# Triangular inverse of an RWKV-7 chunk: a forward and a backward unit share the products of a level

**Trace summary.** How to read it: one execution, slowest core, us unless ns; L and a number is a source line. 1 busy time by engine, 2 the same in 40 slices (tenths; PEclk the granted TensorE clock), 3 DMA queues, 4 the chain that set the end, 5 groups by cost and what they waited for, 6 DMA issues and landing times.

```text
span 2337.0 us, 32712 instructions
## 1 busy us (share of the span) xinstructions
PE 2179.5 (93%) x13152; PEld 1958.8 (84%) x13152; DVE 1119.6 (48%) x1769; ACT 847.6 (36%) x1378; POOL 161.9 (7%) x150
## 2 busy tenths in 40 slices
PE   5999999898998998999989999898898899899997
PEld 3999989556877887999979999794577888899997
DVE  3334444665555444444444444537556444544444
ACT  4333344343324324333343333433422432443333
POOL 1000012002220000000000000200022200100001
PEclk9999999999999999999989999998989999999999
DMA  7545443241103345333343334431500033332322
GB/s 286 211 179 195 174 175 127 90 170 53 39 37 126 145 169 209 109 137 124 116 163 115 133 134 169 186 127 63 196 3 1 1 126 144 126 107 100 144 103 77
DMA packets 43960, 297.42 MB, mean 127 GB/s; under 512 B 4864, under 2 KB 6208, under 8 KB 14528
## 3 DMA queue, kind: packets, MB, share of 16 engines
q1 hardware_dynamic: 42336, 294.83, 34.2%
q10 hardware_dynamic: 1504, 0.95, 0.1%
HBM read 293.23 MB, written 2.52 MB: 127 GB/s over the span
## 4 chain that ended last, share of the span: by engine, by line
PE 84%; DVE 8%; ACT 3%; issue 2%; DVEq 1%; DMA 1%; ACTq 1%; POOLq 0%
PE ps L455 21%; PE ps L457 21%; PE ps L456 21%; PE ps L796 3%; PE ps L941 3%; PE ps L860 2%; PE ps L498 2%; PE ps L724 1%; DVE w_lo L1262 1%; PE ps L802 1%; DVE big L1522 1%; ACT tmp L993 1%; DMA ring<-wstream 1%; PE ps L779 1%; PE ps L693 1%
## 5 line engine op out<-in xcount | busy, mean ns | idle before, releaser
L1262 DVE TENSOR_TENSOR w_lo<-ring,w_hi 128x1024 fp32r<-128x1024 f32 (+3 forms) x408 | 456.4, 1120 | 809.2 <-ACT w_hi L1012 808.8
L1012 ACT ACTIVATE w_hi<-ring 128x1024 fp32r<-128x1024 f32 (+3 forms) x408 | 395.4, 970 | 764.4 <-PE ps L457 761.7
L455 PE MATMUL ps<-hA_hi,w_hi 128*128 128x384 f32 x1776 | 609.9, 343 | 27.7 <-DVE hA_lo L1248 16.0
L456 PE MATMUL ps<-hA_lo,w_hi 128*128 128x384 f32 x1776 | 603.1, 340 | 0.0
L457 PE MATMUL ps<-hA_hi,w_lo 128*128 128x384 f32 x1776 | 602.7, 339 | 0.0
L455 PEld LDWEIGHTS ps<-hA_hi,w_hi 128*128 128x128 f32 x1776 | 338.2, 190 | 45.9 <-issue 36.7
L456 PEld LDWEIGHTS ps<-hA_lo,w_hi 128*128 128x128 f32 x1776 | 338.6, 191 | 0.3
L457 PEld LDWEIGHTS ps<-hA_hi,w_lo 128*128 128x128 f32 x1776 | 338.2, 190 | 0.0
L455 PE MATMUL ps<-hid_hi,w_hi 128*128 128x384 f32 x704 | 237.0, 337 | 0.0
L457 PE MATMUL ps<-hid_hi,w_lo 128*128 128x384 f32 x704 | 236.9, 336 | 0.0
L456 PE MATMUL ps<-hid_lo,w_hi 128*128 128x384 f32 x704 | 236.9, 336 | 0.0
(11 more groups left out here) (235 smaller groups left out, 2472.0 us busy)
## 6 DMA issues: line engine op xcount, KB each, us to landing
ring<-wstream SPq DMA_DIRECT2D x224, 1024.0 KB, 4.8
ring<-wstream SPq DMA_DIRECT2D x64, 704.0 KB, 4.1
small<-small_d SPq DMA_DIRECT2D x2, 3976.0 KB, 13.9
const<-const_d SPq DMA_DIRECT2D x1, 1992.0 KB, 8.7
x<-x_d SPq DMA_DIRECT2D x1, 1536.0 KB, 14.8
out_y<-x SPq DMA_DIRECT2D x1, 1536.0 KB, 5.1
const<-const_d SPq DMA_DIRECT2D x1, 450.0 KB, 3.6
out_k<-big ACTq DMA_DIRECT2D x2, 128.0 KB, 2.4
```

The source lines that it names most:

```text
L455: mm(out, stat_[0], mov[0], start=start, stop=False)
L456: mm(out, stat_[0], mov[1], start=False, stop=False)
L1012: A(w_hi[:, m % 2, 0:c1 - c0], ring[:, slot, c0:c1], ACT.Copy).then_inc(hi_ready.sem, 1)
L1262: v.tensor_tensor(w_lo[:, m % 2, 0:c1 - c0], ring[:, slot, c0:c1], w_hi[:, m % 2, 0:c1 - c0], ALU.subtract).then_inc(split_ready.sem, 1)
```

**Starting point.**

| | us |
|---|---|
| median of 3 executions | 2342.08 (2335.43 to 2342.38) |
| profiled execution | 2338.83 |
| its span in the trace | 2337.0 |
| busy: PE, DVE, ACT, POOL | 2179.5, 1119.6, 847.6, 161.9 |

**Computes.**

```python
def _rwkv_scan(r, w, k, v, kk, a, s0, reverse):
    def step(S, inp):
        r_t, w_t, k_t, v_t, kk_t, a_t = inp
        sa = jnp.einsum('bhvk,bhk->bhv', S, kk_t)
        S = (S * w_t[:, :, None, :] - sa[..., None] * (kk_t * a_t)[:, :, None, :]
             + v_t[..., None] * k_t[:, :, None, :])
        return S, jnp.einsum('bhvk,bhk->bhv', S, r_t)
```

**Change tried.** A forward unit and the backward unit of the same head share one 128x128 product. `Nm` now holds four matrices instead of eight, each with the forward unit's blocks in the odd block columns and the backward unit's in the even ones. `T` and `Tt` keep eight. The moving operand of the product is picked by block of width w = 2^m: the even blocks of columns from the forward unit's T, the odd ones from the backward unit's (`own`). From the transposes the other blocks are picked (`other`, into a new `Qt`). The groups now hold two heads in both directions (`GROUPS`).

- PE: two products instead of four in steps 1 and 4; four transposes of T per group also at level 1; two transposes instead of four at level 0.
- ACT: copies of 256 columns; at level 6 the whole transpose (512 columns) goes to Tt. At level 1 there is now a copy of the transposes too.
- DVE: T and Tt are updated over 256 columns; level 0's mask covers half of the columns; at level 0 one addition per group instead of two.
- POOL: masks over half of the columns, still two operations per level, with one signal for both; and new, two copies of the unit matrix into halves of T once per round (`eye_ready`).
- Order: `running_sums` moves from level 3 to level 1, `decays` from after levels 3 and 4 to after 1 and 2, `value_factors` to levels 2 and 3, `key_factors` stay at 4 and 5 and now give `factors_ready`. PE's level 0 waits for the masks of both directions.

```diff
+GROUPS = [[2 * g, 2 * g + 1, 4 + 2 * g, 5 + 2 * g] for g in range(2)]
...
+        X, Qt, Nm = view(big, 6144, 4, P), view(big, 6656, 4, P), view(big, 7168, 2, 4, P)
+        def own(at, w, n):
+            return bass.AP(T.tensor, T.offset + at * P, [T.ap[0], [2 * w, n * 64 // w], [4 * P + w, 2], [1, w]])
+        def other(grp, w):
+            v = ps[:, 6 + grp, :]
+            return bass.AP(v.tensor, v.offset, [v.ap[0], [2 * w, 128 // w], [2 * P + w, 2], [1, w]])
+        def own_even(at):
+            return bass.AP(T.tensor, T.offset + at * P, [T.ap[0], [P, 2], [2, 64], [4 * P + 1, 2]])
+        def turned(at, n):
+            return bass.AP(Tt.tensor, Tt.offset + at * P, [Tt.ap[0], [P, n], [4 * P + 64, 2], [1, 64]])
+        def blocks(ap, w):
+            return ap.rearrange("p (k h c) -> p k h c", h=2, c=w)
...
-                                    last = mm(ps[:, 2 + grp, q * P:(q + 1) * P], Nm[:, m % 2, u, :],
-                                              T[:, u, :], start=True, stop=True)
+                                    last = mm(out, Nm[:, m % 2, j, :], own(j, 1 << m, 1), start=True, stop=True)
                             last.then_inc(inv_psum.sem, 1)
-                            if m >= 2:
+                            if m:
                                 for q in range(4):
                                     last = nc.tensor.transpose(ps[:, 6 + grp, q * P:(q + 1) * P],
-                                                               T[:, 4 * grp + q, :], ident)
+                                                               T[:, GROUPS[grp][(q + 2) % 4], :], ident)
...
+                            if rd < 2:
+                                running_sums(rd + 1)
...
-                        if m == 3 and rd < 2:
-                            running_sums(rd + 1)
...
                                 if m < LEVELS - 1:
-                                    last = mm(ps[:, 2 + grp, q * P:(q + 1) * P], Tt[:, u, :], X[:, u, :],
+                                    last = mm(out, Qt[:, j, :], X[:, j, :], start=True, stop=True)
                                 else:
-                                    last = mm(ps[:, 6 + grp, q * P:(q + 1) * P], X[:, u, :], Tt[:, u, :],
+                                    last = mm(out, X[:, j, :], turned(j, 1), start=True, stop=True)
...
+                            if m < LEVELS - 1:
+                                A(blocks(Qt[:, sl, :].rearrange("p a b -> p (a b)"), 1 << m), other(grp, 1 << m),
                                   ACT.Copy).then_inc(tt_ready.sem, 1)
-                        if rd < 2 and m in (3, 4):
-                            decays(rd + 1, (m - 3,))
...
+                        if rd < 2 and m in (1, 2):
+                            decays(rd + 1, (m - 1,))
...
-                            v.tensor_tensor(Nm[:, 0, u - 3:u + 1, :], G[:, u - 3:u + 1, 2, :],
-                                            bcast(C(f"level{d}", P)[:, 0, :], 4), ALU.mult
+                            half = lambda ap: ap.rearrange("p j (k h) -> p j k h", h=2)[:, :, :, 1 - d]
+                            v.tensor_tensor(half(Nm[:, 0, :, :]), half(G[:, u - 3:u + 1, 2, :]),
+                                            half(bcast(C(f"level{d}", P)[:, 0, :], 4)), ALU.mult
...
-                                v.tensor_tensor(T[:, sl, :], T[:, sl, :], pv(2 + grp), ALU.add
+                                v.tensor_tensor(own(2 * grp, 1 << m, 2), own(2 * grp, 1 << m, 2),
+                                                blocks(done, 1 << m), ALU.add).then_inc(t_ready.sem, 1)
...
-                            if rd < 2 and (m, grp) in ((4, 1), (5, 1)):
+                            if rd < 2 and grp == 1 and m in (2, 3):
+                                value_factors(rd + 1, m - 2)
+                            if rd < 2 and grp == 1 and m in (4, 5):
                                 key_factors(rd + 1, m - 4)
-                            if rd < 2 and (m, grp) in ((5, 0), (6, 0)):
-                                value_factors(rd + 1, m - 5)
...
+                    if rd == 0:
+                        pool.wait_ge(exps_ready.sem, exps_ready.at(layer, 2))
+                    else:
+                        pool.wait_ge(turn_psum.sem, turn_psum.at(layer, lev1(rd - 1, LEVELS - 1, 1)))
+                    for d in range(2):
+                        half = lambda ap: ap.rearrange("p j (k h) -> p j k h", h=2)[:, :, :, 1 - d]
+                        last = g_.tensor_copy(half(T[:, 4 * d:4 * d + 4, :]), half(bcast(ident, 4)))
+                    last.then_inc(eye_ready.sem, 1)
```

More of the change, by code:

```diff
@@ L868, in _ @@
                         pe.wait_ge(t_ready.sem, t_ready.at(layer, lev(rd, LEVELS - 1, grp)))
-                        for q in range(4):
-                            u = 4 * grp + q
-                            last = mm(ps[:, 2 + grp, q * 64:(q + 1) * 64], Tt[:, u, :], Fm[:, u, :],
+                        for q, u in enumerate(GROUPS[grp]):
+                            last = mm(ps[:, 2 + grp, q * 64:(q + 1) * 64], Tt[:, (u + 4) % 8, :], Fm[:, u, :],
                                       start=True, stop=True)
@@ L881, in _ @@
                         pe.wait_ge(u_ready.sem, u_ready.at(layer, 2 * rd + grp + 1))
-                        for u in range(4 * grp, 4 * grp + 4):
+                        for u in GROUPS[grp]:
                             d, p, hh = UNITS[u]
@@ L1709, in _ @@
                 for rd in range(3):
+                    if rd == 0:
+                        pool.wait_ge(exps_ready.sem, exps_ready.at(layer, 2))
+                    else:
+                        pool.wait_ge(turn_psum.sem, turn_psum.at(layer, lev1(rd - 1, LEVELS - 1, 1)))
[3 more added lines that the diff above has]
+                    last.then_inc(eye_ready.sem, 1)
                     for m in range(1, LEVELS):
-                        for grp in range(2):
+                        for d in range(2):
                             if m == 1:
-                                pool.wait_ge(gram_masked.sem, gram_masked.at(layer, 8 * rd + 4 * grp + 4))
-                                if rd == 0:
-                                    pool.wait_ge(exps_ready.sem, exps_ready.at(layer, 2))
-                            if m >= 2:
-                                pool.wait_ge(inv_psum.sem, inv_psum.at(layer, inv_x(rd, m - 2, grp)))
-                                pool.wait_ge(t_ready.sem, t_ready.at(layer, lev(rd, m - 2, grp)))
-                            g_.tensor_tensor(Nm[:, m % 2, 4 * grp:4 * grp + 4, :],
-                                             G[:, 4 * grp:4 * grp + 4, 2, :],
-                                             bcast(C(f"level{grp}", P)[:, m, :], 4), ALU.mult
-                                             ).then_inc(level_masked.sem, 1)
+                                pool.wait_ge(gram_masked.sem, gram_masked.at(layer, 8 * rd + 4 * d + 4))
+                            elif d == 0:
+                                pool.wait_ge(inv_psum.sem, inv_psum.at(layer, inv_x(rd, m - 2, 1)))
+                            half = lambda ap: ap.rearrange("p j (k h c) -> p j k h c", h=2, c=1 << m)[:, :, :, 1 - d]
+                            last = g_.tensor_tensor(half(Nm[:, m % 2, :, :]), half(G[:, 4 * d:4 * d + 4, 2, :]),
+                                                    half(bcast(C(f"level{d}", P)[:, m, :], 4)), ALU.mult)
+                        last.then_inc(level_masked.sem, 1)
                 add_squares(layer, 2)
```

75 lines of the change are left out of this document (35 added, 40 removed).

**Predicted.** PE was taken to bound each level up to step 4, the way through DVE after it. Gains 19.1 + 17.9 + 4.3 + 10.0 + 8.4 - 2.4 + 4 = 61.3 turned 2338.8 into 2277.5; median forecast 2281, range 2264 to 2308.

**After the run.** Faster: a run takes 3.1% less time than it did.

The changed kernel took 2267.70 us (median of 4 runs, 2265.68 to 2273.83), the kernel before 2339.89, measured beside it: ratio 0.969 with an interval of 0.967 to 0.972, so 72 us or 3.1% faster. The forecast was 2281 with 2264 to 2308. The time lies inside the stated range, 13 us under the forecast and 2 us under the working's own range (2270 to 2291). The profiled execution took 2268.87 us against 2338.8 before: 69.9 us less, where the sum of the prediction was 61.3.

A forecast was written before the change was run, and what follows sets the result against it.

The forecast's parts named there:

- model of a level: Plain level: 1.78 us from X to step 4, then 1.28 to the next X; 3.06 against 4.65, gaining 1.59.
- Both main rivals: X's picked operand streams slowly, 2308 us, chance 0.12; short operations cost what 512 columns did, 2295 us, chance 0.13.
- Level 6: Last level of each round: 3.18 us forecast against 4.62, a gain of 1.44 in each of six rounds, 8.6.
- Slower: Rival: the granted clock falls in the levels because PE idles 0.39 us in each; 2364 us, chance 0.05.
- Nothing: Rival: an unseen wait, POOL's mask or the decays, takes a level's 1.6 us back; within 0.3%, chance 0.04.
- The wait behind the copy of f: Levels 2 and 3: value factors delay DVE's copy before the output products, some 0.3 us in four rounds, 1.2 lost.
- The first round's copies: POOL's unit-matrix copies slow DVE's factors before the first round's grams: twice 0.6 us per layer, 2.4 lost, bounds 0 and 5.
- The clock: Level 0 to level 2: PE's shorter wait before level 0 recovers lower-clock time; 4 us taken, bounds 0 and 10.
- that term's 4.3: Level 1 shortens from 1.78 + 2.00 to 1.78 + 1.28 us: 0.72 in each of six rounds, 4.3 gained.
- that new wait: Level 0's transposes wait for both directions' masks; said to cost nothing, as the second direction's mask was the late one anyway.
- The second group of L871: After level 6: starts 0.97 us after the first group instead of 1.32, without value factors between; 0.35 x 4 = 1.4 gained.
- the masks: Level-0 masks on DVE beside POOL: about 1.1 us instead of 1.80, twelve on the chain, 8.4 gained.

**Why the prediction was right, and where its sizes were off.**

**Right, and shown.** The model of a level (records at 0.11, 0.31 from PE to its reader, 0.11 back) gave 3.06 and the trace has 3.05; doubling X and doubling step 4 move a level by 0.90 and 0.50 as it says. These levels are 39 of the 68 us. Both main rivals fell: the records of X stay at 0.11 (0.12 in level 1), ACT's copies take 0.38 and the update 0.42. Level 6 came at 3.22 where 3.18 was forecast. "Slower" needed the lower clock in most of the levels' time; level 1 alone saw it. "Nothing" needed a wait inside the levels; none appeared.

**The wait behind the copy of f: 1.2 forecast, nothing found.** In level 3 of the changed kernel's first round, DVE's copy and the products that need it:

```profile
563.82 0.68 DVE L1571 COPY tmp<-ps 128x512 f32<-128x512 f32 x1
...
564.80 0.85 PEld L861 LDWEIGHTS ps<-big,V 128*64 128x64 f32 x16 [0.17 <-issue]
```

The copy ends at 564.50, PE can use it at 564.61, and its transposes keep it until 564.60. The value factors do delay the copy, by 0.9, but it is just in time, and level 3 is as long in the third round, which has no factors (5.14 and 5.15). The operations of DVE follow each other 0.33 to 0.34 apart when they don't depend on each other, and I had added full durations of 0.42.

**The first round's copies: 2.4 forecast, 0.4 measured.** The step that failed is the price of POOL's copy beside DVE, taken from POOL's masks. The timeline of the changed kernel, POOL and DVE together:

```profile
537.08 0.41 DVE L1506 TENSOR_TENSOR small<-kk,small 64x256 f32<-64x256 f32 x1
537.20 1.11 POOL L1734 COPY big<-const 128x256 f32<-128x256 f32 x2 [161.11 <-ACT pmid L1160]
537.42 0.62 DVE L1506 TENSOR_TENSOR small<-r,small 64x256 f32<-64x256 f32 x1
538.05 0.54 DVE L1506 TENSOR_TENSOR small<-kk,small 64x256 f32<-64x256 f32 x1
538.51 0.42 DVE L1506 TENSOR_TENSOR small<-r,small 64x256 f32<-64x256 f32 x1
```

Two factors take 0.62 and 0.54 instead of 0.41. From the end of the last exponential to the first gram it is 4.13 us instead of 3.90 in both layers: 0.2 per layer, not 1.2.

**The clock: 4 forecast within 0 to 10, 7 to 8 measured.** The count of records from level 0 to level 2 was exceeded by 12.9 us in six rounds before. After, the shortest rounds (1.30 and 4.35, and 0.87 more with the state products) are exceeded by 4.7 in the first profile and 6.3 in the second, so 6.6 to 8.2 came back. Those shortest rounds are 0.24 longer each than the 5.41 that the forecast's count gives (6.13 less 0.72), so 1.4 of that term's 4.3 did not come. A window on a fall that remained, the second round of layer 1 in the changed kernel:

```profile
1704.50:1708.50 4.00, 4.00 (x23) 3.83 (x23) 0.65 (x2) 2.28 (x8) 1.80 (x3) 0.57 0.01 2
```

PE is busy for all of it and gets 23 records done, at a clock near the lower of its two levels; the kernel with POOL's masks later did 44 in 4 us at 1.00 in its level 1. The prediction had PE wait 2.0 us before level 0. Its weight loads there, in the first round and in this one, against 3.32 in the earlier trace rows:

```profile
551.96 0.42 PEld L811 LDWEIGHTS ps<-const,big 128*128 128x128 f32 x4 [2.97 <-DVE big L1538]
...
1703.49 0.42 PEld L811 LDWEIGHTS ps<-const,big 128*128 128x128 f32 x4 [3.94 <-DVE big L1538]
```

It waits 2.97 in four rounds and 3.95 in the last two, because both directions' transposes now stand behind both masks: before, those of the first direction ran between and split the wait. The prediction had priced that new wait at nothing; this is the step of it that was wrong. Taken over the two profiles of the changed kernel and the one with the old order, the clock fell behind all six waits of 3.95 and behind six of the twelve of 2.97. Behind the twelve waits of 2.13 and 2.59 in the two profiles with POOL's masks later it never fell. That the term came out within its bounds and above its middle value is luck, as the wait it was reasoned from is not the one that came.

**The second group of L871 and the masks** came out near the forecast, 2.0 against 1.4 and 8.3 against 8.4, the first for another reason than stated. The weight loads of both groups now run as one:

```profile
576.44 1.87 PEld L882 LDWEIGHTS ps<-tmp,big 128*128 128x128 f32 x16
```

The second group starts 0.89 after the first, not 0.97: the prediction had taken the busy time of eight loads, the last one's end included, for the distance to the ninth. Before, it was 1.32, and 1.05 in the third rounds, which have no value factors; it is 0.89 even in the run that puts these back. Which of the halved operations freed it no run isolates.

The terms in the rounds sum to 68.3 instead of 63.7, 4.6 more. Outside the rounds the profiles gained 1.5, the first rounds' copies included, where the sum had -2.4: 3.9 more. 61.3 + 4.6 + 3.9 = 69.8, against 69.9 between the profiled executions.

**What to carry to other kernels.**

When a chain alternates between engines, write one period as a few segments (issue per record, delay to the reader, operation, delay back), compute it for both groups, and check which engine is late at each join: here that gave a plain level within 0.01 us. Before filling an engine's gap, subtract its own work from the segment and add the switch: two gaps of 0.36 and 0.39 were counted where there was one of 0.4, and each piece put in cost 0.38 for switching alone. And look for two engines that start on the same memory on one signal: letting the one off the chain wait for the other's end was worth more here (10 to 13 us) than any of the finer reorderings, provided that it doesn't then run beside another operation of the same kind on the chain, as it did in the kernel before. A bracket in the timeline names one releaser of several: check when it ended before believing it.

**What the runs showed of the hardware.**

- **A mask over every second word runs at full rate.** L1538 reads and writes single words two apart: 426 ns alone for 256 columns, where operations on neighbouring words take 420. The Trainium skill's Vector Engine (DVE) Microarchitecture Reference, "Measured stream behaviour on trn2", gives the full rate only to runs of two or more neighbouring words; this trace does not agree for hops of two words. It may for long ones: L1547's destination alternates at every word between two matrices 513 words apart, while its other operands are read in a row. It takes longer than L1554, also over 256 columns:

```profile
L1547 DVE TENSOR_TENSOR big<-ps,const x12: 625/640/648, 552.5 to 1746.5; 128x256 f32<-128x256 f32 x12
```
```profile
L1554 DVE TENSOR_TENSOR big<-big,ps x60: 420/420/424, 558.8 to 1768.6; 128x256 f32<-128x256 f32 x60
```

  That is 0.86 ns a column more; that the destination is the cause is argued from the two forms, not tested. In the changed kernel it is hidden under KB's transposes; in the run that moves those away it sets the start of level 1.
- **DVE and POOL, both reading two operands in SBUF, nearly take turns.** 1.80 for the pair of 1.27 and 0.69; 1.11 for 0.73 to 0.84 and 0.43; and L1533 in the kernel before with POOL's masks later, 1.38 beside a mask and 0.68 alone. POOL's copy of one operand delays DVE by 0.1 to 0.2 per operation only. The Trainium skill's SBUF — State Buffer, "Who interferes with whom", has the whole instruction blocked when both read SBUF; the masks agree, and for the copies these rows show less than their full 0.42 each.
- **POOL's mask over 256 columns takes 728 ns, over 512 columns 1272 to 1280:** nearly in proportion, so halving was worth it there too.
